# More places for the high halves of the weights late in a decoder layer, and earlier splits around its second norm

## What was changed

The high halves get 15 places late in the program: 6 as before, 2 in the memory of `gated` and `sbq` from ret_o 6 on, 3 in the memory of the gates from mem_q 0 on, and 4 in the memory of the keys `mk` from mem_o 5 on. The 3 + 4 places of the gates and keys are no longer given to raw chunks. `lead` is 9 for the feed-forward chunks instead of 4. The `hi_to` and `lo_to` calls around the memory attention get farther targets and other positions; ahead of the second norm ScalarE now splits up to ffn_in0 5 and VectorE up to ffn_in0 3, where it split up to mem_o 7 before.

```diff
-RING, LEAD = 6, 4
+RING, LEAD, LEAD_FFN = 6, 4, 9
...
     ("sb_o", SB_WIDTH // P - 1): (AT["sb_o", SB_WIDTH // P - 1] + RAW + RAW_WINDOW,
-                                  range(RAW + RAW_WINDOW, FIRST_MEM)),
-    ("mem_v", 4): (AT["mem_v", 4] + FIRST_MEM, ON_MEM_KEYS),
-    ("mem_v", KT - 1): (AT["mem_v", KT - 1] + FIRST_MEM + len(ON_MEM_KEYS),
+                                  range(RAW + RAW_WINDOW, RAW + RAW_WINDOW + RAW_HEADS)),
+    ("mem_v", KT - 1): (AT["mem_v", KT - 1] + RAW + RAW_WINDOW + RAW_HEADS,
                         [s for s in range(FIRST_MEM, SLOTS) if s not in ON_MEM_KEYS]),
...
+HI_SPARE, HI_GATES = 2, RAW_GATES
+HI_FREED = {AT["ret_o", 6]: range(RING, RING + HI_SPARE),
+            AT["mem_q", 0]: range(RING + HI_SPARE, RING + HI_SPARE + HI_GATES),
+            AT["mem_o", 5]: range(RING + HI_SPARE + HI_GATES, RING + HI_SPARE + HI_GATES + len(ON_MEM_KEYS))}
+HI_SLOT, HI_BEFORE = {}, {}
+order, last_user = [*range(RING)], {}
+for i in RING_ITEMS:
+    order = [*HI_FREED.get(i, ()), *order]
+    slot = order.pop(0)
+    order.append(slot)
+    HI_SLOT[i], HI_BEFORE[i] = slot, last_user.get(slot)
+    last_user[slot] = i
...
 def lead(name, k, ahead=LEAD):
 
+    if name.startswith("ffn"):
+        ahead = LEAD_FFN
     r = RING_AT[AT[name, k]] + ahead
...
             def hi_to(end):
                 for i in range(split[0], end):
                     act.wait_ge(raw_loaded[RAW_SLOT[i]], 16 * RAW_USE[i])
-                    if i in RING_AT and RING_AT[i] >= RING:
-
-                        act.wait_ge(ring_used, RING_AT[i] - RING + 1)
+                    if HI_BEFORE.get(i) is not None:
+
+                        act.wait_ge(ring_used, RING_AT[HI_BEFORE[i]] + 1)
+                    if HI_SLOT.get(i) in range(RING + HI_SPARE, RING + HI_SPARE + HI_GATES) and HI_BEFORE[i] is None:
+                        act.wait_ge(mix_ready, 2)
...
-            hi_to(lead("mem_q", KT - 1))
+            hi_to(lead("mem_q", KT - 1, 6))
...
-            hi_to(lead("mem_v", 1))
+            hi_to(lead("mem_v", 1, 7))
             turn_high("mem_q", 0)
             turn_high("mem_q", 1)
-            hi_to(lead("mem_v", KT - HALVED - 1, HALVED + 1))
+            hi_to(AT["mem_o", 5])
...
             turn_high("prob", 0)
             turn_high("prob", 1)
-            hi_to(AT["mem_o", 2])
+            hi_to(AT["mem_o", 6])
...
             for m in range(2):
                 act.wait_ge(mv_ready, m + 1)
                 mem_values_high(0, m)
+                hi_to((AT["mem_o", 7], AT["ffn_in0", 1])[m])
             turn_high("mem_out", 0)
...
-            hi_to(AT["mem_o", 6])
+            hi_to(AT["ffn_in0", 4])
             turn_high("mem_out", 2)
             turn_high("mem_out", 3)
-            hi_to(lead("mem_o", KT - 1))
+            hi_to(AT["ffn_in0", 6])
             norm_root(1)
...
-            lo_to(lead("mem_v", 1))
+            lo_to(lead("mem_v", 1, 7))
             turn_low("mem_q", 0)
             turn_low("mem_q", 1)
-            lo_to(lead("mem_v", KT - HALVED - 1, HALVED + 1))
+            lo_to(AT["mem_o", 2])
...
+            lo_to(AT["mem_o", 3])
             dve.wait_ge(exp_done, MEM_HEADS)
...
-            lo_to(AT["mem_o", 1])
+            lo_to(AT["mem_o", 4])
             mem_values_low(0, 0)
-            lo_to(AT["mem_o", 2])
             mem_values_low(0, 1)
+            lo_to(AT["mem_o", 5])
             dve.wait_ge(sum_inverted, 1)
             scale_attended(0)
+            lo_to(AT["mem_o", 6])
             scale_attended(1)
             turn_low("mem_out", 0)
+            lo_to(AT["mem_o", 7])
             mem_values_low(1, 0)
             turn_low("mem_out", 1)
             mem_values_low(1, 1)
-            lo_to(AT["mem_o", 4])
+            lo_to(AT["ffn_in0", 0])
             scale_attended(2)
             scale_attended(3)
+            lo_to(AT["ffn_in0", 1])
             turn_low("mem_out", 2)
-            lo_to(AT["mem_o", 5])
+            lo_to(AT["ffn_in0", 2])
             turn_low("mem_out", 3)
-            lo_to(AT["mem_o", KT - 1] + 1)
+            lo_to(AT["ffn_in0", 4])
             norm(1, 2, ("mem_o", KT - 1), x1, x2)
             turn_low("x2", 0)
-            lo_to(AT["ffn_in0", 2])
             turn_low("x2", 1)
```

More of the change, by code:

```diff
@@ L212, in layer_program @@
         w_hi = sb(ctx, "w_hi", [P, RING, D], F32R)
-        gated = sb(ctx, "gated", [P, D])
-        sbq_hi, sbq_lo = pair(ctx, "sbq", [P, HALF])
+        with ExitStack() as st:
+            gated = sb(st, "gated", [P, D])
+            sbq_hi, sbq_lo = pair(st, "sbq", [P, HALF])
+        hi_spare = sb(ctx, "hi_spare", [P, HI_SPARE, D], F32R)
         ident = sb(ctx, "ident", [P, P])
@@ L227, in layer_program @@
             gate_bias = sb(st, "gate_bias", [P, D])
+        with ExitStack() as st:
+            hi_gates = sb(st, "hi_gates", [P, HI_GATES, D], F32R)
         raw_gates, lo_gates = slots("gates", RAW_GATES)
@@ L277, in layer_program @@
             mv_hi, mv_lo = pair(st, "mv", [P, 2, D])
+        with ExitStack() as st:
+            hi_mem = sb(st, "hi_mem", [P, RAW_MEM, D], F32R)
         raw_mem, lo_mem = slots("mem", RAW_MEM)
@@ L341, in parts @@
                 return tuple(t[:, 4 * k:4 * k + 4, :].rearrange("p k t -> p (k t)") for t in (memT_hi, memT_lo))
-            return w_hi[:, RING_AT[i] % RING, 0:width(i)], raw_lo(i)
+            s = HI_SLOT[i]
+            for group in (w_hi, hi_spare, hi_gates):
+                if s < group.shape[1]:
+                    return group[:, s, 0:width(i)], raw_lo(i)
+                s -= group.shape[1]
+            return hi_mem[:, ON_MEM_KEYS[s] - FIRST_MEM, :], raw_lo(i)
         def raw_as_parts(i):
```

## The program it belongs to

```python
y_sb = stick_breaking_attention(sb_q, sb_k, sb_v) @ w_sb_o
y_ret = (silu(r_g) * head_norm(retention(r_q, r_k, r_v))) @ w_ret_o
mix = (gates[:, :, 0] * y_sb + gates[:, :, 1] * y_ret) @ w_mix_o
x = layer_norm(DN_ALPHA * x + mix, ln1_g, ln1_b)
xa = memory_cross_attention(x, mem, w_mem_q, w_mem_kv, w_mem_o)
x = layer_norm(DN_ALPHA * x + xa, ln2_g, ln2_b)              # the second norm
f = x @ w_ffn_in
ff = (silu(f[..., :FFN_HIDDEN]) * f[..., FFN_HIDDEN:]) @ w_ffn_out
x = layer_norm(DN_ALPHA * x + ff, ln3_g, ln3_b)
```

## The kernel as it stood

| what | value |
|---|---|
| median of three runs | 499.22 us |
| the profiled execution | 498.48 us |
| its span, slowest core (all cores) | 496.7 us (495.1 to 496.7) |
| granted TensorE clock of the cores, of full speed | 0.993 to 0.997 |
| TensorE matmul busy | 483.4 us (97%) |
| VectorE busy | 362.4 us (73%) |
| ScalarE busy | 279.6 us (56%) |
| chain that ended last | PE 90%, DVE 6%, DMA 1%, ACT 1% |
| DMA | 107.57 MB, mean 217 GB/s |

### Its profile

How to read it: one execution, slowest core, us unless ns; L and a number is a source line. 1 busy time by engine, 2 the same in 40 slices (tenths; PEclk the granted TensorE clock), 3 DMA queues, 4 the chain that set the end, 5 groups by cost and what they waited for, 6 DMA issues and landing times.

```text
span 496.7 us, 6207 instructions; the slowest of 8 cores (495.1 to 496.7 us)
## 1 busy us (share of the span) xinstructions
PE 483.4 (97%) x2357; PEld 396.5 (80%) x2357; DVE 362.4 (73%) x427; ACT 279.6 (56%) x358; POOL 25.1 (5%) x14
## 2 busy tenths in 40 slices
PE   6999999999999999999999999999999899999994
PEld 5888888888888888888888898897887688888883
DVE  3759774378555544837869789899558899889896
ACT  4554122368453354735667765658547677679671
POOL 0000000000000000210111900000000000000000
PEclk8999999999999999999999999999999999999998
DMA  8999301288566298820110999999979999999901
GB/s 208 320 329 301 129 0 44 85 228 275 193 196 201 97 269 278 248 92 2 42 44 0 270 330 313 321 334 309 330 250 268 332 338 335 313 334 334 325 5 42
DMA packets 30413, 107.57 MB, mean 217 GB/s; under 512 B 3504, under 2 KB 3888, under 8 KB 30384
## 3 DMA queue, kind: packets, MB, share of 16 engines
q1 hardware_dynamic: 30384, 107.18, 67.5%
HBM read 106.64 MB, written 0.52 MB: 216 GB/s over the span
## 4 chain that ended last, share of the span: by engine, by line
PE 90%; DVE 6%; DMA 1%; issue 1%; ACT 1%; SPq 0%; ACTq 0%; DVEq 0%
PE ps L473 87%; PE ps L516 3%; DVE lo_first L1135 2%; DMA raw_first<-windowT 1%; DVE stats L1382 1%; DVE lo_gates L1135 0%; ACT w_hi L918 0%; DVE mq L1395 0%; DVE x L1395 0%; DVE x L1390 0%; DVE mq L1390 0%; DVE mq L1379 0%; DVE x L1379 0%; DVE mix_sb L1361 0%; DVE mix L1353 0%
## 5 line engine op out<-in xcount | busy, mean ns | idle before, releaser
L1135 DVE TENSOR_TENSOR lo_first<-raw_first,w_hi 128x1024 fp32r<-128x1024 f32 (+1 forms) x103 | 122.5, 1231 | 25.8 <-ACT w_hi L918 25.7
L918 ACT ACTIVATE w_hi<-raw_first 128x1024 fp32r<-128x1024 f32 (+1 forms) x109 | 108.8, 1046 | 21.3 <-PE ps L473 14.9
L473 PE MATMUL ps<-w_hi,x_hi 128*128 128x512 f32 x208 | 70.4, 396 | 2.3 <-ACT x_hi L918 2.3
L473 PE MATMUL ps<-w_hi,x_lo 128*128 128x512 f32 x208 | 71.2, 401 | 0.0
L473 PE MATMUL ps<-lo_first,x_hi 128*128 128x512 f32 x174 | 59.6, 402 | 0.0
L473 PEld LDWEIGHTS ps<-w_hi,x_hi 128*128 128x128 f32 x208 | 39.2, 189 | 12.2 <-ACT x_hi L918 3.0
L473 PEld LDWEIGHTS ps<-w_hi,x_lo 128*128 128x128 f32 x208 | 39.7, 191 | 9.6
L473 PE MATMUL ps<-w_hi,tb_hi 128*128 128x512 f32 x120 | 45.6, 402 | 1.1 <-DVE lo_first L1135 1.1
L473 PE MATMUL ps<-w_hi,tb_lo 128*128 128x512 f32 x120 | 44.9, 395 | 0.0
L473 PEld LDWEIGHTS ps<-lo_first,x_hi 128*128 128x128 f32 x174 | 33.2, 191 | 7.7
L1135 DVE TENSOR_TENSOR lo_mem<-raw_mem,w_hi 128x1024 fp32r<-128x1024 f32 x24 | 27.9, 1218 | 1.0 <-ACT w_hi L918 1.0
(11 more groups left out here) (244 smaller groups left out, 1010.9 us busy)
## 6 DMA issues: line engine op xcount, KB each, us to landing
raw_first<-stream SPq DMA_DIRECT2D x101, 512.0 KB, 8.7
raw_mem<-stream SPq DMA_DIRECT2D x24, 512.0 KB, 18.2
raw_gates<-stream SPq DMA_DIRECT2D x19, 512.0 KB, 14.9
raw_heads<-stream SPq DMA_DIRECT2D x16, 512.0 KB, 19.0
raw_window<-stream SPq DMA_DIRECT2D x15, 512.0 KB, 17.2
raw_first<-tokens SPq DMA_DIRECT2D x8, 512.0 KB, 6.7
raw_first<-windowT SPq DMA_DIRECT2D x5, 512.0 KB, 14.0
ln_gain<-rows SPq DMA_DIRECT2D x3, 512.0 KB, 18.4
```

What stands on the lines that cost most here:

```text
L473: return pe.matmul(out, l, r, start=start, stop=stop, skip_group_check=True)
L918: act.activation(parts(i)[0], raw_as_parts(i), ACT.Copy).then_inc(hi_done, 1)
L1135: dve.tensor_tensor(lo, raw_as_parts(i), f32(hi), ALU.subtract).then_inc(lo_done, 1)
```

## Expected

The prediction took the matrix engine to bound the kernel where the change acts; gains of 1.2, 1.1 and 0.3 us sum to 2.6 us, and it forecast 496.7 us, 2.5 less than 499.22, range 495.2 to 499.4.

## On the chip

Run time went up by 0.78%.

The changed kernel takes 503.02 us (502.25 to 504.08, six runs) against 498.85 us of the kernel before in the same rounds. The ratio is 1.0078, 95% interval 1.0066 to 1.009: slower by 4 us, where 2.5 us less had been forecast.

A forecast was written before the change was run, and what follows sets the result against it.

The forecast's parts named there:

- 1.2 us for low halves of mem_o that are ready ahead of the second norm: Before the second norm: with the last three mem_o low halves ready, the norm starts at about 385.1 instead of 386.36 us.
- 1.1 us for a split that no longer stands behind it: After the second norm: the first feed-forward matmul no longer waits for a 1.14 us split, now ahead of the norm.
- 0.3 us in the first feed-forward matmuls: The 72 matmuls following the first feed-forward matmul: they took 17.12 instead of 16.80 us, so 0.3 us is gained.
- the stream would end near 476 us instead of 470: Weight loads: seven of 31 raw places become high-half places, so the stream ends some 6 us later.
- the last chunk is needed at about 480: End of the weight stream: the last chunk, loaded near 476 us, is needed only at about 480 us.
- nothing behind it should take this back: Feed-forward stage: the 2.6 us gain stays, as the steady stage runs at the matmuls' pace before and after.
- The way to the other side: End of feed-forward: starved loads or held-back hidden activations make matmuls wait some 5 us; about 502 us; chance of slower 0.14.
- I count no loss there: Ahead of the second norm: seven more splits fill time in which VectorE now waits, so no loss is counted.

## Review

### Why the prediction was wrong

**The main cause.** The change made the kernel 4 us slower because it let ScalarE and VectorE split weights nine chunks ahead up to the very end of the stream. Both engines take their steps in the order of the program: on core 7 the transposes of the fifth group's hidden activations had ended at 475.5 us, and ScalarE came to them at 479.97 us, behind the high half of the last chunk. Around the last feed-forward group a target of a chunk plus nine is the end of the stream, so the split of these hidden activations came to stand behind both halves of the last chunk of weights. That chunk now lands late, as seven of the 31 raw places had become places for high halves. TensorE, which needs the hidden activations 6.5 us before it needs the last chunk (480.59 and 487.12 us on core 0 of the kernel before), waited 2.5 to 3.8 us on five of eight cores and 1.1 us on a sixth, and after it ran for a few us at half clock. With only the lead around the last group put back to 4, and all else of the change kept, the kernel took 496.37 us, 0.9953 of the kernel before (0.9936 to 0.997), against 503.02 us.

**The gain came, nearly in the size forecast.** The prediction counted 1.2 us for low halves of mem_o that are ready ahead of the second norm, 1.1 us for a split that no longer stands behind it, and 0.3 us in the first feed-forward matmuls, 2.6 us in all. The trace after shows 1.2, 1.1 and 0.1 us on core 0. Two of these terms need a word. For the first, the prediction lets 18 matmuls of 4.2 us start at 380.71 us, which puts the norm at 384.9 us and not at the 385.1 that it goes on with; its own figures would make the term 1.5 us, and 1.2 was measured. The third took the first 72 feed-forward matmuls to be held up, as they took 0.32 us more than the 72 behind them; after the change they still do (16.98 against 16.66 us), and what was gained there is 0.14 us in each of the two. With the lead put back to 4 everywhere the whole kernel is at 0.9954 of before, 2.3 us less.

**The loads were late about as forecast, but what they meet was not.** The prediction said that the stream would end near 476 us instead of 470. After the change the split of the last chunk starts between 472.3 and 481.4 us on the eight cores, 476.5 in the mean. Later loads alone were harmless: the kernel before with 24 instead of 31 raw places took 1.0003 of its time (0.9988 to 1.0017).

**The step that failed** is "the last chunk is needed at about 480", and with it "nothing behind it should take this back". The prediction names no row for the 480. In the trace before, TensorE of core 0 multiplies by the last chunk from 487.12 us on. What it needs at 480.59 us is the fifth group's hidden activations, and the change itself had put their split behind that chunk, on ScalarE and on VectorE. So the load is needed earlier than the chunk is. On core 7 it took 3.1 us from the start of the last high half to the first matmul with these activations, and TensorE was ready for them at 478.3 us, some 2 us earlier than in the kernel before (480.2 us), which fits the gain. So the last high half had to start by 475.2 us; it started at 479.0 us, and the wait was 3.8 us. On the core with no wait the last high half started 82.8 us after the first feed-forward matmul, and on every other core the wait was what that difference exceeded 82.8 us by, within 0.1 us. To read the need of a load one has to follow the queue that handles it, to the first thing behind it that TensorE waits for.

**The way to the other side was named rightly and weighed too low.** The prediction also said that splitting nine chunks ahead may hold the hidden activations back until late chunks land, with a time of 502 us; 503.02 was measured. It got a chance of 0.14. The check that was left out is to count the chunks up to the end of the stream. Behind the chunk from which the lead ahead of the fifth group's hidden activations is counted stand two chunks of ffn_in of the last group, four of ffn_out of the fifth and two of ffn_out of the sixth. That makes eight, just what a target of nine takes in.

**"I count no loss there", said of the splits that were moved ahead of the norm,** held for VectorE (TensorE waited for no low half of a weight there), and for ScalarE on most cores. On one core the exps of the memory attention waited behind a high half whose load had just landed, and TensorE waited 3.3 us. It did not set the time: with three instead of five high halves ahead of the exps, and that wait gone on all cores, the kernel still took 502.58 us; and together with the lead of 4 the same edit moved the time from 496.87 to 496.19 us, within the intervals of the two.

What stays open: the whole difference between the change with and without the late targets is some 6 us, and the wait with the slower clock behind it makes 5.5 us of that on core 7 (3.8 and 1.7). The rest was not taken apart; which core is the slowest changes from run to run. Nor was a lead of 9 with all 31 raw places tried, since the new places for high halves lie in their memory. So that the late targets alone, with loads as early as before, would have cost nothing is not shown.

### What to carry to other kernels

A distance by which work is prepared ahead, in a queue that runs in order, has to shrink toward the end of the stream: there "nine ahead" means "all that is left", and every step behind it then waits for the last load. Before lengthening such a distance, list for each step behind it when its consumer needs it and when the last chunk ahead of it lands, on the slowest core rather than on one. And when memory is moved from loading ahead to preparing ahead, the two effects meet: later loads alone were harmless here, so was the longer distance in the groups before the last, and late loads with a distance that reached the end of the stream cost more than the gain.

### What the runs showed of the hardware

A wait of TensorE can cost more than its length. Behind the wait of 3.78 us on core 7 of the changed kernel the first matmuls of 512 columns started 0.23 us apart, then for about 3 us they started 0.43 us apart, and then 0.23 us again, while the granted clock of the two stretches of 5 us stood at 0.84 and 0.82, and at 0.50 from 483.6 to 486.4 us. The 12 matmuls behind the wait took 4.33 us; behind a wait of 1.1 us, on core 1, they took 2.99, close to the 2.8 us of the kernel before. The Trainium skill, "TensorE: Matmul & The Clock Gate", section "What's actually happening", says that the array's clock has two levels, 1.2 GHz after idleness and 2.4 GHz after sustained work. The trace agrees: the distance nearly doubled and came back. The same page, section "Wait — 56ns, not 53.3ns?", gives 426.7 and 215.7 ns from start to start at 512 columns. The first agrees with the 0.43 us seen here; at the full clock this kernel, which loads new weights for each matmul, shows 16.63 / 72 = 0.231 us (72 matmuls of core 0 from 424.08 us on, at a granted clock of 1.00), and the measurement decides.

The eight cores run the same program, but their loads do not stand at the same point of it: after the change the last high half started between 82.8 and 86.7 us after the core's first feed-forward matmul. From 395 to 470 us all eight load at the same pace (24.6 to 24.9 MB each). They differ ahead of that: from 375 to 395 us core 0 moved 6.2 MB and core 7 moved 4.8 MB; where this comes from was not followed. Before the change no core waited for its loads here, and the spans lay within 1.6 us; after it they lay within 9.1 us.
